# Convolution beside the token-major projections, second conditioning inside the DeltaNet units, output norm tile by tile inside attention, eight ring slots for the experts

## The diff under test

1. `convolve(i)` moves on DVE from behind the rotary embedding into the token-major stage, one after each chunk n = 0, 4, 8, ... 20; its SiLU on ACT stands behind chunks n = 3, 7, ... 23. The convolution's scratch lies elsewhere (in RL).
2. The 8 loads of conditioning between the projections and DeltaNet are gone; each of the first four DeltaNet units now does 4 loads instead of 2, one after the other in two banks.
3. The squares have two buffers (`squares`, `norms`), and ACT squares tile j+1 before it takes the inverse root of tile j.
4. The output norm is done tile by tile. Tiles 0 to 3 get squares and sums on DVE, logarithm and exponential on ACT in attention, two jobs after the tile's last job, and scaling on DVE four jobs after it. Tile 4 follows at the end; the low parts of the turned outputs (`outputs_low`) come behind it.
5. `M_SLOTS` is 8 instead of 6 for the experts' loads.

```diff
-M_SLOTS, M_HI = 6, 4
+M_SLOTS, M_HI = 8, 4
-ADA_EARLY = 8
+ADA_UNIT = 4
...
+        ADA_BLOCKS = [(0, ADA_FIRST)] + [(i, i + ADA_UNIT) for i in range(ADA_FIRST, ADA_LOADS, ADA_UNIT)]
...
@@ PE, between projections and DeltaNet
-                pe.wait_ge(s_scond, 2 * l + 2)
-                conditioning(ADA_FIRST, ADA_FIRST + ADA_EARLY, (6, 7))
-
-                pe.wait_ge(a_ada, 4 * ADA_LOADS * l + 4 * (ADA_FIRST + ADA_EARLY))
                 for j in range(4):
...
-                        mm = pe.matmul(bank(2 * j + g, 0, HALF), blocks, sq[:, g * HALF:(g + 1) * HALF], start=True, stop=True)
+                        mm = pe.matmul(bank(2 * j + g, 0, HALF), blocks, squares[j % 2][:, g * HALF:(g + 1) * HALF], start=True, stop=True)
@@ PE, DeltaNet unit n
-                        i = ADA_FIRST + ADA_EARLY + 2 * n
-                        rows_of(i, (3, 7))
-                        rows_of(i + 1, (3, 7))
-                        columns_of(i, (3, 7))
-                        columns_of(i + 1, (3, 7))
+                        if n == 0:
+                            pe.wait_ge(s_scond, 2 * l + 2)
+                        conditioning(*ADA_BLOCKS[n + 1], (3, 7))
@@ ACT, token-major chunks
+                    if n % 4 == 3:
+                        i = n // 4
+                        act.wait_ge(v_conv, 6 * l + i + 1)
+                        act.activation(FT[:, 6 + i, :], conv_y[:, (i % 2) * TOK:(i % 2 + 1) * TOK], ACT.Silu).then_inc(a_silu, 1)
@@ ACT, inverse norms
+                square(0)
+                for j in range(4):
+                    if j < 3:
+                        square(j + 1)
+                    inverse_norm(j)
@@ ACT, attention
+                def output_norm(t):
+                    ss = ssq[:, t * (H_DN + H_DF):(t + 1) * (H_DN + H_DF)]
+                    act.wait_ge(v_var, NORMS * l + t + 1)
+                    link(act.activation(ss, ss, ACT.Ln))
+                    act.activation(ss, ss, ACT.Exp, scale=-0.5).then_inc(a_rstd, 1)
...
                         if j + 2 < hi:
                             exps(j + 2)
+                        for t in range(TILES - 1):
+                            if j == tile_end[t] + 2:
+                                output_norm(t)
@@ DVE, token-major chunks
                     v.tensor_copy(VT[:, t, c * 256:c * 256 + w], bank([0, 1, 2, 3, 6, 7][n % 6], 0, w)).then_inc(v_tokm, 1)
+                    if n % 4 == 0 and n < 24:
+                        convolve(n // 4)
@@ DVE, attention
                         if j > lo:
                             outputs(j - 1)
+                        for t in range(TILES - 1):
+                            if j == tile_end[t] + 2:
+                                square_sums(t)
+                            if j == tile_end[t] + 4:
+                                normalize(t)
                         move_last(j)
...
-                for t in range(TILES):
-                    square_sums(t)
...
+                square_sums(TILES - 1)
...
+                normalize(TILES - 1)
                 for t in range(TILES):
...
-                    if t:
-                        outputs_low(t - 1)
-                outputs_low(TILES - 1)
+                    outputs_low(t)
```

150 lines of the change are left out of this document (70 added, 80 removed).

## The program it belongs to

```python
def adaln(cond, w, b):                       # "conditioning": six vectors of 1024 per layer
    m = silu(cond) @ w + b
# mixer: one combined projection, then three kinds of heads side by side
qa, ka, va, qkv_b, gate_b, a_b, b_b, qc, kc, vc = split_proj(h @ w_in_l)
oa = neighbourhood_attend(...)               # 6 heads, "na"
# DeltaNet, 4 heads, forward and backward
u = silu(short_conv(qkv, conv_w))            # depthwise, CONV_K = 5 taps, 768 features
q = l2norm(q) * HEAD_DIM ** -0.5; k = l2norm(k)
o_f, s_f = gated_delta_chunked(...);  o_b, s_b = gated_delta_chunked(reversed ...)
ob = rms_norm(o_f + rev(o_b), onorm) * silu(gate)
# differential attention, 6 heads, "df": two softmaxes per head
oc = rms_norm(diff_attend(...), subln) * (1.0 - lam_init)
x  = layer_norm(ALPHA * x + gate * (concatenate([oa, ob, oc]) @ w_out))
# channel mixer: layer 0 dense SwiGLU; layer 1 eight experts, the best two of each token
y = y + gates[:, e:e + 1] * swiglu(t, wg[e], wu[e], wd[e])
```

## Where the time went without the edit

| | us |
|---|---|
| median of 3 runs | 3464.98 (3456.19 to 3466.65) |
| the profiled execution | 3466.47 |
| its span, from the first to the last instruction | 3464.8 |
| busy: PE / DVE / ACT / POOL | 2955.9 / 1785.1 / 1284.8 / 337.2 |
| mean granted TensorE clock, as a share of full speed | 0.902 |

### One profiled run, no edit

The page is one execution under the profiler, slowest core; times in us unless marked ns, Lnnn a source line. Parts: engine busy times, 40 slices in busy tenths (PEclk is TensorE's granted clock), DMA queues, the critical chain, the costliest instruction groups (busy, mean ns, idle before and its releaser), DMA issues.

```text
span 3464.8 us, 48262 instructions
## 1 busy us (share of the span) xinstructions
PE 2955.9 (85%) x19932; PEld 2639.4 (76%) x19932; DVE 1785.1 (52%) x2666; ACT 1284.8 (37%) x1886; POOL 337.2 (10%) x335
## 2 busy tenths in 40 slices
PE   6995888896899999799768889965999889898992
PEld 5993788675799899599657867764888788887882
DVE  2214344567622222432424446674777777777776
ACT  2114121344222121121141224422666666666662
POOL 0000221100200000100012220021000000000002
PEclk8995898798999999799669969987999999999996
DMA  5243110100121222412311010003888888988893
GB/s 197 82 164 112 50 43 9 54 1 1 50 73 64 89 73 67 157 63 74 116 45 50 27 54 1 1 13 153 311 310 330 293 334 305 329 309 321 314 328 140
DMA packets 76504, 477.22 MB, mean 138 GB/s; under 512 B 10224, under 2 KB 13808, under 8 KB 26864
## 3 DMA queue, kind: packets, MB, share of 16 engines
q1 hardware_dynamic: 52672, 316.84, 25.1%
q0 software_dynamic: 23616, 157.30, 12.5%
HBM read 455.49 MB, written 27.53 MB: 139 GB/s over the span
## 4 chain that ended last, share of the span: by engine, by line
PE 68%; DVE 15%; DMA 5%; issue 4%; ACT 4%; POOL 3%; SPq 0%; DVEq 0%; ACTq 0%; POOLq 0%
PE psum L1245 11%; PE psum L1144 9%; PE psum L812 7%; PE psum L1265 5%; PE psum L835 5%; PE psum L1174 4%; PE psum L927 3%; PE psum L944 3%; PE psum L1105 3%; DVE ring_rounded L1612 3%; PE psum L1052 2%; PE psum L1010 2%; PE psum L1017 2%; DVE stage_rounded L1612 2%; PE psum L1037 2%
## 5 line engine op out<-in xcount | busy, mean ns | idle before, releaser
L1245 PE MATMUL psum<-stage_rounded 128*128 128x256 f32 x3488 | 588.7, 292 | 58.6 <-DVE ring_rounded L1612 37.5
L1245 PEld LDWEIGHTS psum<-stage_rounded 128*128 128x128 f32 x3488 | 515.2, 196 | 81.0 <-DVE ring_rounded L1612 51.6
L1612 DVE TENSOR_TENSOR ring_rounded<-ring,stage_rounded 128x2048 fp32r<-128x2048 f32 (+1 forms) x193 | 425.2, 2216 | 7.8 <-ACT stage_rounded L1543 7.8
L1543 ACT CAST stage_rounded<-ring 128x2048 fp32r<-128x2048 f32 (+1 forms) x193 | 358.3, 1858 | 171.0 <-DMA ring<-in_moe_gu 85.2
L1265 PE MATMUL psum<-stage_rounded 128*128 128x512 f32 x874 | 264.2, 408 | 32.8 <-DVE ring_rounded L1612 21.6
L1245 PE MATMUL psum<-ring_rounded,stage_rounded 128*128 128x256 f32 x1000 | 288.5, 288 | 0.0
L1265 PEld LDWEIGHTS psum<-stage_rounded 128*128 128x128 f32 x874 | 166.9, 193 | 80.9 <-DVE ring_rounded L1612 30.7
L1612 DVE TENSOR_TENSOR stage_rounded<-stage,stage_rounded 128x2048 fp32r<-128x2048 f32 (+1 forms) x96 | 212.9, 2227 | 1.3 <-ACT stage_rounded L1543 1.3
L1445 ACT ACTIVATE stage<-psum,arena 128x640 f32<-128x640 f32 (+1 forms) x180 | 126.5, 706 | 229.3 <-DVE arena L1928 229.3
L1543 ACT CAST stage_rounded<-stage 128x2048 fp32r<-128x2048 f32 (+1 forms) x96 | 179.4, 1869 | 74.4 <-PE psum L1265 29.3
L1245 PEld LDWEIGHTS psum<-ring_rounded,stage_rounded 128*128 128x128 f32 x1000 | 197.5, 197 | 0.4
(11 more groups left out here) (297 smaller groups left out, 6114.2 us busy)
## 6 DMA issues: line engine op xcount, KB each, us to landing
ring<-in_moe_gu SPq DMA_DIRECT2D x63, 1024.0 KB, 6.6
ring<-in_moe_gu POOLq DMA_DIRECT2D x62, 1024.0 KB, 7.0
ring<-in_ada SPq DMA_DIRECT2D x48, 1024.0 KB, 4.8
stage<-in_moe_gu SPq DMA_DIRECT2D x31, 1024.0 KB, 6.3
stage<-in_moe_gu POOLq DMA_DIRECT2D x31, 1024.0 KB, 5.5
ring<-in_moe_down SPq DMA_DIRECT2D x28, 1024.0 KB, 6.7
ring<-in_moe_down POOLq DMA_DIRECT2D x28, 1024.0 KB, 5.9
ring<-in_unit SPq DMA_DIRECT2D x22, 1024.0 KB, 4.8
```

Source lines behind the costliest of these rows:

```text
L1245: mm = pe.matmul(bank(h % 2, 0, 2 * P), r32(x[:, cols]), w[:, k, :], start=(k == 0 and m == 0), stop=(k == KD - 1 and m == 2))
L1543: act.copy(r32(M_HIGH[q % M_HI][:, 0:n]), M_SLOT[q % M_SLOTS][:, 0:n]).then_inc(a_mhi, 1)
L1612: v.tensor_tensor(r32(w), w, high(M_HIGH[q % M_HI][:, 0:n]), ALU.subtract).then_inc(v_mlo, 1)
```

## Expected

PE bounds projections; DVE, then ACT, the gap before DeltaNet; PE and DVE alternate in attention; PE, with short load waits, the experts. -94 + 10 + 32 - 29 - 38 = -119 from 3466.5 gives 3347.5, median 3346; 8-in-10 range 3308 to 3388.

## On the chip

New time over old: 0.965, so faster.

The changed kernel takes 3341.35 us (median of 4 runs, 3338.44 to 3341.73) against 3462.65 for the kernel before, run beside it: a ratio of 0.965, 95% interval 0.9633 to 0.9667. The forecast was 3346. The profiled execution took 3338.44 us with a span of 3336.7; it was the fastest of the four.

A forecast was written before the change was run, and what follows sets the result against it.

The forecast's parts named there:

- Pre-DeltaNet: Between projections and turn of keys: turn starts at 288.2 instead of 335.4, 47.2 us a layer, -94 in both.
- The convolutions' cover beside the projections: In the projections: convolutions of 4.8 us each, 29 us a layer, cost nothing; smallest margin for low parts 2.8 us.
- Four loads in a DeltaNet unit: DeltaNet: two more loads cost 1.2 us for each of eight units, +10; bounds nothing and 25.
- the turn of 364.01: In a DeltaNet unit: PE's turn starts 2.7 us late; the second direction's, waiting for POOL until 366.58, ends 1.2 later.
- Output norm in attention: Attention: DVE 2.5 and ACT 1.7 us a tile, taken as 4.0, four tiles, two layers: +32; bounds 12 and 66.
- Tail: After attention: gate rows begin at 849.8 instead of 864.4, 14.6 us a layer, -29.
- The block: Tail: DVE held up beside GpSimd's low part; tile 4's small instructions end at 838.7, not 834.2; without it -37.
- Eight slots: Experts: 6.2 us more room for loads, items 2.6 us less, 17 x 2.6 = 44, taken as -38; bounds -50 and -15.
- an undisturbed item: Experts: with eight slots items near 55 us at full clock, taken as 55.7, against a mean of 58.3.
- for loads still late beside the row stores: Experts: a deduction for late loads that lowers the gain from 44 to 38 us.
- (a): Rival, experts: eight slots give nothing since transfers are at their rate; kernel 3384 us; chance 0.12.
- (b): Rival, attention and DeltaNet: insertions cost their whole length, delays never caught up, +66 and near +25; kernel 3395; chance 0.13.

The follow-up runs named there:

- the kernel with one credit more: Against the changed kernel, the fourth conditioning load of a DeltaNet unit is asked for once the last unit's loads are used up; 3323.96 us, ratio 0.9593 to the kernel before.

## Looking back

### Why the prediction was right, and where its terms were off

**Pre-DeltaNet, -94, measured -93.1.** Right in its parts. The convolutions' cover beside the projections held: no low part of a weight is the releaser of a long wait there. The chain of square, logarithm, table loads and exponential was put at 4.67 us a tile and 4.0 without a square, from the earlier trace rows; L1381's table loads start at 274.28, 278.97 and 283.03, which is 4.69 and 4.06. The prediction didn't say how the 47.2 divide; the runs did, but for the conditioning's share.

**Four loads in a DeltaNet unit, +10, measured +20.7.** The mis-sized term. The late fourth load was seen, with its issue behind the first column step and its landing. The step that failed is "the turn of 364.01 is 2.7 late, but the second direction's turn waited until 366.58 anyway for POOL and ends some 1.2 later". It priced rows and columns behind the load at the clock PE had before the wait. They ran at the lower one, 1.93 and two times 1.01 us in place of 1.07 and 0.61, and in the first unit the turn began 4.1 us later than before instead of 2.7. From the second unit on the wait also took from the first direction's turn the higher clock that it has when the load is in time (0.64 us for four products), and the second direction's turn ended 2.8 later instead of 1.2. The units paid 1.3 to 4.5 us each. With the load in time the extra work costs 1.3 to 1.4 us a layer, not 5.

**Output norm in attention, +32, measured +38.4.** Right in mechanism, near in size. It was put down as 2.5 a tile for VectorE and 1.7 for ScalarE, less something. The copy came about as late as forecast: PE waited 1.52 us for it at three of the four tiles and 2.63 at the first. What the 1.7 left out is what the delay brings behind it, further waits for VectorE's copy and more busy time of PE at a lower mean clock; with them ScalarE's visit costs 2.7 to 3.2 a tile by two runs. VectorE's share would then be 2.3 to 1.9, under its 2.5. The rule of the Trainium skill, ScalarE: Activation LUTs, section "Table sets: the hidden batching unit", that logarithm and exponential can share a set was set aside for the built order, and the trace has two loads of 1.28 us in each visit.

**Tail, -29, measured -34.5.** Right in mechanism, 2.7 us a layer short. The gate rows were forecast 14.6 earlier and came 16.2 earlier: the last six half tiles were priced at 0.98 each, from the earlier trace rows, and took 4.5 us in all instead of 5.9. The rest lies behind their start, where the gate rows themselves were 0.9 shorter. The block was there (4.47 us) and its removal gave 3.6 a layer, where the prediction had 4. The Trainium skill, SBUF — State Buffer, section "Who interferes with whom", says that a tensor-scalar instruction can take the shared port as well and that whoever issues first keeps it; GpSimd began 0.05 us earlier here, and the row agrees.

**Eight slots, -38, measured -59.4.** The other mis-sized term, beyond its bound of -50. The failed step is "what then remains is in an undisturbed item: 55 us at full clock ... I take items of 55.7". The item of the earlier trace rows was taken for undisturbed because it was the fastest. It was only the least disturbed: with loads in time items take 54.7 or 53.1. PE's waits before the gate and up products (L1245) fell from 58.6 us to 11.0. So an item lost 58.1 - 54.4 = 3.7 us in place of 2.6, 55 us over fifteen, and the other 4 lie in the first and the last. The 6 us that were taken off "for loads still late beside the row stores" were wrong too: ACT waited 0.2 us for loads in all.

**The sum** was 9 us off in the span (-119 against -128), because DeltaNet's +10.7 and attention's +6.4 stood against -5.5 and -21.4. That two mis-sized terms had opposite signs was luck, and so was a part of the 4.7 us between 3346 and the measured median: the profiled executions that the stages are read from lay 3.8 above the median before the change and 2.9 below it after. None of the rivals came about. (a) fell with the stage at 329 GB/s and its items at 340 and more, above the 310 of the earlier trace rows; (b)'s claim that nothing is caught up was closest in DeltaNet.

### What to carry to other kernels

A wait can cost PE more than its length: behind the waits of 2.6 us here the products ran at the lower clock, behind two of 1.52 they didn't. So price what follows at both clocks. Count a ring in time: between a load's issue and its use there must be the landing, and the fastest item of a late ring is no proof of what the engines can do; one more slot or credit, tried alone, is. When small work is put into a loop, look for the place where its engine waits anyway and put it ahead of that wait, not behind: the same instructions cost 3.2 us a tile more in one place than in another one or two jobs on.

### What the runs showed of the hardware

PE's clock can differ over the same code with like waits, even within one execution. The attention of the kernel with one credit more, layer 0 and layer 1 (length, busy PE, PEld, DVE, ACT, POOL, clock, DMA share, GB/s):

```profile
564.00:807.00 243.00, 216.79 (x1179) 155.95 (x1180) 156.83 (x406) 108.50 (x258) 12.32 (x6) 0.88 0.06 20
1946.00:2193.00 247.00, 221.61 (x1181) 159.91 (x1182) 157.40 (x408) 108.94 (x258) 12.32 (x6) 0.86 0.06 20
```

PE's waits in these two add up to 25.2 and 24.0 us. The kernel before shows it too, 221.8 us at 0.92 and 224.5 at 0.90. Between kernels, layer 1's attention took 242.3 us in the changed one and 246.8 in the one with a credit more; PE's waits in it add up to 26.3 and 24.0 us, the code of the stage is the same, and each of these stretches holds the visit of the third insertion. First the changed kernel's:

```profile
2113.00:2143.00 30.00, 26.17 (x159) 19.11 (x160) 21.66 (x54) 14.76 (x32) 0.00 (x0) 1.00 0.00 1
```

And that of the kernel with one credit more:

```profile
2096.00:2126.00 30.00, 27.65 (x149) 20.34 (x148) 20.43 (x52) 14.32 (x29) 0.00 (x0) 0.89 0.00 1
```

In the first the granted clock stayed at 1.00, which is 2.4 GHz; in the second it stood at 1.2 GHz for a part of the stretch, a mean of 0.89. The items of the experts show two lengths with the same sign, 53.1 us at 1.00 and 54.7 at 0.97, and PE's busy time in them differs by as much (50.70 and 52.20). And DeltaNet in layer 0, the same code in nine of these kernels but for what stands around it, took 270.7 to 274.4 us in one profiled execution of each. The changed kernel's was the shortest, so an estimate from the other eight puts its +20.7 nearer +23. What decides whether the clock falls is left open.
